# An encoder block with 32 experts: width code on fetch-block edges, jumps between widths, and the unit table inside the attention stage

### Which function is being tuned?

```python
logits = (hf @ w_router) + b_router
top_val, top_idx = lax.top_k(logits, TOP_K)          # 4 of 32
gates = jax.nn.softmax(top_val, axis=-1)
...
def expert_block(args):
    tok, e = args
    xb = hf[tok]
    act = _clamped_swiglu(xb @ w_gate_up[e] + b_gate_up[e])   # 1024 -> 2 x 1024 -> 1024
    return act @ w_down[e] + b_down[e]
...
out = jnp.zeros((n_tok, D)).at[sorted_tok].add(sorted_gate[:, None] * y_sorted)
```

### What was edited?

The table of units, the bias transposes and their constants are worked out in phase_b: the bias loads and transposes in the last cycles of its tile loop, the counts when the last tile's mask is there, the rest behind the tile loop. The slot numbers and tokens of unit 0 and the first two weight slots are requested at the end of phase_b. In phase_c, TensorE's code is a body for each width, each begun on the edge of a fetch block (nc.body), and the end of a unit reads the next unit's width and branches to that body. The test for the second block's width starts from width 128 on (SECOND). The arithmetic of the table is moved as it was. The other parts of the diff are the same code at its new place.

```diff
+def by_width(eng, width, some, body):
+
+    if len(some) == 1:
+        return body(some[0][1])
+    half = len(some) // 2
+    with eng.If(width < some[half][0]):
+        by_width(eng, width, some[:half], body)
+    with eng.Else():
+        by_width(eng, width, some[half:], body)
+
+
+def field_of(eng, m, field, unit, most):
+    return eng.value_load(m.tab[0:1, field * P:(field + 1) * P][:, bass.ds(unit, 1)], min_val=0, max_val=most)
+
+
+def slots_of(nc, m, d, unit, n):
+
+    pool = nc.gpsimd
+    first = field_of(pool, m, 1, unit, E * SEQ - UNIT)
+    pool.dma_start(m.idx[:], d.slots[bass.ds(first, UNIT), :].rearrange("(b p) c -> p b c", p=P)).then_inc(m.idx_in, 16)
+    pool.wait_ge(m.idx_in, n)
+
+
+def gather(nc, m, d, unit):
+
+    def some(b, n=P):
+
+        nc.gpsimd.indirect_dma_start(m.xg[0:n, b, :], None, d.h[:],
+                                     bass.IndirectOffsetOnAxis(ap=m.idx[0:n, b, 0:1], axis=0)).then_inc(m.xg_in[b], 16)
+
+    some(0)
+    width = field_of(nc.gpsimd, m, 2, unit, len(WIDTHS) - 1)
+    by_width(nc.gpsimd, width, SECOND, lambda n: some(1, max(n - P, FEW)))
...
+    r = Map(nc, wide + 4 * SLOT_BYTES)
+    m.cnt, m.nun, m.cum, m.one, m.le, m.tmp, m.ef = (r.put(x, [P, E]) for x in ("cnt", "nun", "cum", "one", "le", "tmp", "ef"))
+    m.widths = r.put("widths", [P, len(WIDTHS) - 1])
+    m.fit = r.put("fit", [P, len(WIDTHS) - 1])
+    m.classes = r.put("classes", [P, len(WIDTHS)])
+    m.upto = r.put("upto", [P, len(WIDTHS)])
+    m.row = r.put("row", [P, 1])
+    m.tcol = r.put("tcol", [P, 8])
+    m.nint = r.put("nint", [1, len(WIDTHS) + 1], I32)
+    m.lane, m.keyd, m.below, m.perm = (r.put(x, [P, P]) for x in ("lane", "keyd", "below", "perm"))
+    m.tab = r.put("tab", [1, P * FIELDS], I32)
+    m.bg = r.put("bg", [P, E * FS])
+    m.bl = r.put("bl", [P, E * FS])
+    m.bd = r.put("bd", [P, E * KD])
+    m.rawg = r.put("rawg", [P, 2, 2 * P])
+    m.rawd = r.put("rawd", [P, 2, P])
+    m.table_end = r.at
...
+            def biases():
+                sp.wait_ge(sc_v[HEADS - 1], TILES)
+                rows_ = d.b_gate_up.rearrange("e (j c) -> (e j) c", j=FS)
+                sp.dma_start(m.rawg[:], rows_.rearrange("(r p) c -> p r c", p=P)).then_inc(raw_in, 16)
+                rows_ = d.b_down.rearrange("e (j c) -> (e j) c", j=KD)
+                sp.dma_start(m.rawd[:], rows_.rearrange("(r p) c -> p r c", p=P)).then_inc(raw_in, 16)
+
             run(sp, {"project_b": lambda i, tile: load_x(i, tile) if i == 0 else None, "project_x": project_x,
-                     "scale_r": scale_r, "query": lambda i, tile: carry(i, tile) if i == 1 else None})
+                     "scale_r": scale_r, "query": lambda i, tile: carry(i, tile) if i == 1 else None},
+                biases, TILES + 1)
...
+            sp.wait_ge(tab_v, 1)
+            sp.wait_ge(m.idx_in, 16)
+            e = field_of(sp, m, 0, 0, E - 1)
+            for i in range(2):
+                expert_weights(sp, m, d, i, e).then_inc(m.c_w[i], 16)
...
+            def table_consts():
+
+                pool.wait_ge(sc_v[HEADS - 1], TILES)
+                pool.sem_inc(met_p, 1)
+                nc.gpsimd.iota(m.row[:], [[0, 1]], base=0, channel_multiplier=1, allow_small_or_imprecise_dtypes=True).then_inc(t_consts, 1)
...
+            pool.wait_ge(h3_out, 16 * TILES)
+            pool.wait_ge(tab_v, 1)
+            slots_of(nc, m, d, 0, 16)
+            gather(nc, m, d, 0)
...
+                if tile.last:
+                    pe.wait_ge(bias_v, 1)
+                    nc.tensor.matmul(att[:, 0:E], m.ones[:], m.seen[:], start=True, stop=False)
+                    nc.tensor.matmul(att[:, 0:E], m.ones[:], mask[:], start=False, stop=True).then_inc(cnt_mm, 1)
...
+                pe.wait_ge(yaT_v, TILES)
+                pe.wait_ge(raw_in, 32)
+                for r in range(2):
+                    nc.tensor.transpose(att[:, r * P:(r + 1) * P], m.rawg[:, r, 0:2 * P:2], m.ident[:])
+                    nc.tensor.transpose(att[:, 512 + r * P:512 + (r + 1) * P], m.rawg[:, r, 1:2 * P:2], m.ident[:])
+                    last = nc.tensor.transpose(att[:, 1024 + r * P:1024 + (r + 1) * P], m.rawd[:, r, :], m.ident[:])
+                last.then_inc(braw_mm, 1)
...
+            pe.wait_ge(key_v, 1)
+            nc.tensor.matmul(att[:, 512:512 + P], m.ones[:], m.keyd[:], start=True, stop=True).then_inc(key_mm, 1)
+            nc.tensor.matmul(att[0:1, 1024:1024 + len(WIDTHS)], m.ones[:, 0:1], m.upto[:], start=True, stop=True).then_inc(key_mm, 1)
+            pe.wait_ge(perm_v, 1)
+            for f in range(FIELDS):
+                last = nc.tensor.matmul(att[0:1, 1536 + f * P:1536 + (f + 1) * P], m.tcol[:, FIELD[f]:FIELD[f] + 1], m.perm[:],
+                                        start=True, stop=True)
+            last.then_inc(tab_mm, 1)
...
+                dve.wait_ge(braw_mm, 1)
+                nc.vector.tensor_copy(m.bg[:], att[:, 0:2 * P])
+                nc.vector.tensor_scalar(m.bl[:], att[:, 512:512 + 2 * P], 1.0, None, ALU.add)
+                nc.vector.tensor_copy(m.bd[:], att[:, 1024:1024 + 2 * P]).then_inc(bias_v, 1)
...
+            dve.wait_ge(cnt_mm, 1)
+            dve.wait_ge(t_consts, 7)
+            nc.vector.tensor_copy(m.cnt[:], att[:, 0:E])
...
         def _(sp):
-            rows = d.b_gate_up.rearrange("e (j c) -> (e j) c", j=FS)
-            sp.dma_start(rawg[:], rows.rearrange("(r p) c -> p r c", p=P)).then_inc(raw_in, 16)
-            rows = d.b_down.rearrange("e (j c) -> (e j) c", j=KD)
-            sp.dma_start(rawd[:], rows.rearrange("(r p) c -> p r c", p=P)).then_inc(raw_in, 16)
-
             count = n_units(sp)
             e = expert_of(sp, 0)
-            for i in range(SLOTS):
-                if i == 2:
-                    for b in range(UB):
-                        sp.wait_ge(xg_in[b], 16)
+            for b in range(UB):
+                sp.wait_ge(xg_in[b], 16)
+            for i in range(2, SLOTS):
                 expert_weights(sp, m, d, i, e).then_inc(w_in[i], 16)
             with sp.Fori(1, count) as u:
                 e = expert_of(sp, u)
...
-            slots_of(0, 16)
-            fetch(0, 16)
+            pool.wait_ge(xg_in[0], 16)
+            pool.wait_ge(xg_in[1], 16)
+            pool.sem_inc(met_p, 1)
             nc.gpsimd.tensor_copy(mid[:], idx[:]).then_inc(mid_p, 1)
             pool.wait_ge(mid_p, 1)
-            slots_of(1, 32)
+            slots_of(nc, m, d, 1, 32)
+            pool.sem_inc(met_p, 1)
             pool.wait_ge(x_tr[2], 1)
...
                 if n <= P:
-                    with pe.If(width_of(pe, u1) < WIDTHS.index(P) + 1):
+                    with pe.If(next_width < WIDTHS.index(P) + 1):
                         turn_x(2, u1, 1)
                         turn_x(3, u1, 1)
...
+            pe.wait_ge(zero_p, 1)
+            count = n_units(pe)
+            at = pe.alloc_register("unit_at")
+            pe.reg_mov(at, 0)
+            entry = nc.cur_bb
+
+            def go(width, own, following, name):
+
+                here = [(k, f"width{k}") for k in own] + [(following, f"on_{name}")] * (following < len(WIDTHS))
+                for k, body in here + [(k, f"width{k}") for k in range(following + 1, len(WIDTHS))]:
+                    pe.br_eq(width, k, on_true=body, on_false=f"{name}_not{k}")
+                    nc.switch_bb(f"{name}_not{k}")
+                pe.br("no_more")
+                if following < len(WIDTHS):
+                    nc.switch_bb(f"on_{name}", parent=entry)
+                    pe.addr_align(bass.FETCH_BLOCK_INSTRUCTIONS, offset=0, max_nops=0)
+                    pe.br(f"width{following}")
+
+            go(width_of(pe, 0), (), 0, "first")
             for c, n in enumerate(WIDTHS):
-                begin, end = units_upto(pe, c - 1), units_upto(pe, c)
-                with pe.If(begin < end):
-                    with pe.Fori(begin, end) as u:
-                        u1, u2 = pe.snap(u + 1), pe.snap(u + 2)
-                        w1, w2 = pe.snap(16 * u + 16), pe.snap(16 * u + 32)
-                        unit(n, u, u1, w1, (u2, w2))
+                with nc.body(f"width{c}", parent=entry, valid_engines=[pe.engine]):
+                    u = pe.snap(at, min_val=0, max_val=MAX_UNITS - 1)
+                    u1, u2 = pe.snap(u + 1), pe.snap(u + 2)
+                    w1, w2 = pe.snap(16 * u + 16), pe.snap(16 * u + 32)
+                    next_width = width_of(pe, u1)
+                    unit(n, u1, w1, (u2, w2), next_width)
+                    pe.reg_add(at, at, 1)
+                    pe.br_lt(at, count, on_true=f"again{c}", on_false="no_more")
+                    nc.switch_bb(f"again{c}")
+                    go(next_width, (c,), c + 1, f"past{c}")
+            nc.switch_bb("no_more", parent=entry)
             turn_last(n_units(pe) + 1)
```

More of the change, by code:

```diff
@@ L67, in expert_weights @@
     return eng.dma_start(m.w[i][:], src.rearrange("(k p) n -> p k n", p=P))
+NARROW = (96, 112)
+WIDTHS = NARROW + tuple(range(P, UNIT + 1, 8))
```

(223 more changed lines are left out.)

19 lines of the change are left out of this document (1 added, 18 removed).

### What did one profiled run look like?

How to read it: one execution, slowest core, us unless ns; L and a number is a source line. 1 busy time by engine, 2 the same in 40 slices (tenths; PEclk the granted TensorE clock), 3 DMA queues, 4 the chain that set the end, 5 groups by cost and what they waited for, 6 DMA issues and landing times.

```text
span 2660.7 us, 54322 instructions
## 1 busy us (share of the span) xinstructions
PE 2434.2 (91%) x22047; PEld 2129.7 (80%) x22048; DVE 931.3 (35%) x2550; ACT 589.8 (22%) x1425; POOL 269.5 (10%) x328
## 2 busy tenths in 40 slices
PE   7999996899999739998887999999999999999975
PEld 4777773566665429997887999999999998999975
DVE  1232323344443324553433434434333332322211
ACT  2121211333333203322122122221221121111101
POOL 0000001011111011111101101111011000100000
PEclk9999997999999859998998999999999999999987
DMA  8400005000100149999887888888888776766520
GB/s 298 63 8 16 0 1 208 24 33 32 52 36 32 40 177 376 369 369 359 276 282 275 280 290 293 293 285 281 271 280 261 260 260 206 236 219 231 183 54 16
DMA packets 239936, 500.43 MB, mean 188 GB/s; under 512 B 16768, under 2 KB 19352, under 8 KB 239792
## 3 DMA queue, kind: packets, MB, share of 16 engines
q1 hardware_dynamic: 223568, 452.90, 47.3%
q0 software_dynamic: 16224, 45.34, 8.3%
HBM read 460.58 MB, written 33.42 MB: 186 GB/s over the span
## 4 chain that ended last, share of the span: by engine, by line
PE 59%; issue 4%; DMA 1%; DVE 0%; POOLq 0%; POOL 0%; DVEq 0%; ACT 0%; ACTq 0%
PE c_gu L1424 37%; PE c_gu L1444 18%; PE c_y L1398 2%; PE c_tr L1391 2%; DMA idx<-slots 0%; DMA xg<-h_rows,idx 0%; POOL out L1315 0%; PE c_tr L1384 0%; POOLq L1236 0%; DVE xT L1599 0%; DVE c_y L1530 0%; PE c_y L1380 0%; DVE y L1607 0%; POOLq L1244 0%; PE c_y L1372 0%
## 5 line engine op out<-in xcount | busy, mean ns | idle before, releaser
L1424 PE MATMUL c_gu<-xT,w 128*64 128x96 f32 (+10 forms) x11264 | 993.1, 277 | 77.5 <-issue 77.5
L1424 PEld LDWEIGHTS c_gu<-xT,w 128*64 128x64 f32 (+1 forms) x11264 | 981.0, 168 | 84.7 <-issue 84.0
L1444 PE MATMUL c_gu<-aT,w 128*64 128x96 f32 (+10 forms) x5632 | 492.5, 273 | 0.8 <-issue 0.8
L1444 PEld LDWEIGHTS c_gu<-aT,w 128*64 128x64 f32 (+1 forms) x5632 | 476.9, 161 | 7.3 <-issue 5.0
L1517 ACT ACTIVATE sg<-g 128x256 f32<-128x256 f32 x256 | 106.7, 417 | 943.3 <-DVE g L1620 943.3
L1607 DVE TENSOR_SCALAR y<-c_y,cur 128x512 f32<-128x512 f32 x128 | 93.3, 749 | 620.8 <-PE c_y L1398 620.1
L1620 DVE TENSOR_SCALAR g<-c_gu,bg 128x256 f32<-128x256 f32 x256 | 123.9, 484 | 397.7 <-PE c_gu L1424 390.5
L1522 ACT ACTIVATE yT<-c_gu,bd 128x256 f32<-128x256 f32 x256 | 121.2, 473 | 333.0 <-PE c_gu L1444 333.0
L310 PE MATMUL a_cv<-hT,w_in_sb 128*128 128x128 f32 x1536 | 176.6, 277 | 1.3 <-DVE hT L469 1.3
L310 PEld LDWEIGHTS a_cv<-hT,w_in_sb 128*128 128x128 f32 x1536 | 175.2, 194 | 1.6 <-DVE hT L469 1.6
L1311 POOL DMA_INDIRECT xg<-h_rows,idx x66 | 63.5, 962 | 833.6 <-PE c_tr L1391 766.4
(11 more groups left out here) (266 smaller groups left out, 1834.0 us busy)
## 6 DMA issues: line engine op xcount, KB each, us to landing
w<-in_w_gate_up SPq DMA_DIRECT2D x128, 2048.0 KB, 9.7
w<-in_w_down SPq DMA_DIRECT2D x64, 2048.0 KB, 9.3
xin<-in_x SPq DMA_DIRECT2D x16, 512.0 KB, 3.8
w_in_sb<-in_w_in SPq DMA_DIRECT2D x1, 6144.0 KB, 18.0
w_xkv_sb<-in_w_xkv SPq DMA_DIRECT2D x2, 2048.0 KB, 14.0
w_in_sb<-in_w_in SPq DMA_DIRECT2D x1, 4096.0 KB, 30.0
w_out_sb<-in_w_out SPq DMA_DIRECT2D x1, 4096.0 KB, 25.8
xin<-xin SPq DMA_DIRECT2D x8, 512.0 KB, 2.9
```

The costliest lines, as they stand in the source:

```text
L1424: last = nc.tensor.matmul(gup[at:at + m_, j % 4, half * UNIT:half * UNIT + n], w[i][:, k, c + 2 * at + half:c + 2 * (at + m_):2], xT[:, k, ...
L1444: last = nc.tensor.matmul(gup[at:at + m_, i % 4, 0:n], w[s_][:, k, c + at:c + at + m_], aT[:, k, 0:n], start=(k == 0), stop=(k == FS - 1))
```

### How long did it take before?

| | |
|---|---|
| median of 3 runs | 2663.58 us (2660.28 to 2664.13) |
| the profiled execution | 2662.29 us, span 2660.7 us |
| TensorE matmul busy | 2434.2 us, 91% of the span |
| TensorE weight load busy | 2129.7 us (beside the matmuls) |
| VectorE, ScalarE, GpSimd busy | 931.3, 589.8, 269.5 us |
| mean granted TensorE clock | 0.954 |
| chain of waits, by engine | PE 59%, issue 4%, DMA 1% |

### What was predicted before the run?

The prediction took the expert stage to be bound by TensorE, busy about nine tenths of it. From 2663.6 us it took 24 us for the turn and 52 us for the code, giving 2588 us, range 2562 to 2620.

### Faster or slower?

New time over old: 0.9617, so faster.

The changed kernel takes 2560.45 us (median; 2559.39 to 2562.05), the kernel before 2662.69 us in the same comparison: ratio 0.9617, 95% interval 0.9601 to 0.9634, 102.2 us less.

The account below looks back on a forecast made before the run.

Parts of the forecast that it names:

- the pairs are fetches and go: 112-column width: five pairs of TensorE waits, 4.18 and 4.66 us, are code fetched again; a start on an edge saves 45 us.
- The jumps between widths: Expert stage, TensorE code: straight jumps over widths without units leave about 4 us each, some nine jumps; saves 5 to 10 us.
- the other 45 us of waits: TensorE issue waits outside the 112-column pairs, 17.6 and 12.5 us among them, read as jumps over widths without units.
- the fear that they would become dear: Widths that follow each other, almost free before the change, may come to pay 4 us per jump too.
- The turn between the stages: Attention to experts: last slot scatter to first expert matmul falls from 46.2 to about 22 us, saving about 24 us.
- The way to the other side: Added branches make bodies too long; 32 units each pay the 8.8 us pair, about 2832 us; chance of slower 0.04.

### Why the forecast had the direction right and the saving too small

**The main cause.** TensorE's code for 112-column units lay so in its fetch blocks that each of the five returns to its top read the whole body again: 45 packets of the instruction queue over the five returns, against one with the change. That cost 42.9 us of waiting and 12.4 us of matmul time at a lowered clock, 55 of the 102 us, and both went with the place of the code. With the change in full and only this body moved to slot 216, the kernel took 2620.45 us against 2560.45; at slot 100, 2559.03 us; with the old kernel's loops put on block edges and nothing else changed, 2614.95 us against 2661.31. The rest of the gain is about 31 us of waits where TensorE's code jumps over widths without units, and 16 us at the turn from attention to experts. The Trainium skill, page "Runtime: NRT & Kernel Launch", section "Instruction fetch mechanics", gives TensorE's instruction memory as 2048 instructions, refilled in blocks of 256. The size fits here: seven spanned blocks (an estimate from about 1,600 instructions) and one ahead make eight and stay, eight and one ahead do not. The same section says that a taken branch to a target outside a two-page window forces a fetch. The traces differ from that: behind its first return a body of seven blocks read nothing (no packet of the instruction queue in five units), so the measurement decides for the larger store.

**That the pairs are fetches and go: right, with the reason only half so.** The forecast took the pairs of waits at each return of the 112-column code for code fetched again, expected a start on a block edge to end them, and credited 45 us; 42.9 us of the waiting went. But the edge itself is not what counts: with the body at slot 100 it was as fast (2559.03 us). What counts is how many blocks it spans.

**The jumps between widths: the term that was mis-sized most, and the step that failed.** The forecast left nine jumps at 4 us each, and so took only 5 to 10 us off the other 45 us of waits. The saving there was 27 us. Seven of the ten changes between the eleven widths in use go to the next width; they stayed at 1 us or less or did not show, as before the change. Only the three that skip widths show, with waits of 3.6, 3.1 and 2.6 us against 6.2, 4.9 and 17.6 before, and the step from the last unit to the final transposes went from 12.5 to 1.3 us. These four places give 30.6 us; the new end of a unit takes almost 4 us back. In all, the issue waits before expert matmuls and final transposes fell from 90.8 to 19.7 us, with 1.3 us of another cause at the end: 70 us, where 52 were forecast. The 17.6 and 12.5 us stood at three skipped widths each. Around the 17.6 us wait the instruction queue started six packets (2530.5 to 2549.3 us of the kernel before), around the 2.6 us wait of the changed kernel one (2458 to 2462.3 us). So the rows speak for the walk through skipped code, each piece of it fetched, as the cost; no run had the straight jumps alone. The profile before showed the cheap neighbours (waits of about 1 us), and the fear that they would become dear had no row behind it.

**The clock: a term that was missing.** The forecast counted idle time alone. Matmul busy time fell too, from 2434.2 to 2417.7 us with the same matmuls, 15.5 of these 16.5 us in the expert stage and most of it in the 112-column gate and up group (162.3 to 149.9 us). In a unit looked at closely the granted clock was 0.50 for the 9 us that began at the end of its first wait, then 1.00; without the pairs it was 1.00 for the whole unit. With the body at slot 216 the unit's clock was 0.90 again. The Trainium skill, page "TensorE: Matmul & The Clock Gate", section "What's actually happening", says that the array falls to 1.2 GHz when idle and returns to 2.4 GHz under work; the trace agrees, with 0.50 behind 4.3 us of idle and 1.00 in a later stretch of 14 us that was all matmuls. With 42.9 us of waiting 12.4 us of matmul time went, so a microsecond of such waiting cost 1.3.

**The turn between the stages: over-counted by 8 us.** The forecast was 22 us from the last scatter's issue to the first expert matmul, 24 us saved. It is 27.8 us (940.3 to 968.1), and that scatter itself is issued 2.5 us later than before (940.3 against 937.8 us). By steps: the slot read starts 6.9 us behind the last scatter's issue, where 4 us for the landing and some issuing were allowed; the scatter landed in 3.5 us, but the table was ready only after 5.2, so the work moved beside the scatters still came last. The slot read takes 2.5 us, about as forecast. From the first gather's issue to the first transposes it is 11.6 us, where 7 were allowed for the gather with part of the barrier under it. That overlap did not come about: the second gather, issued 1.4 us behind the first, landed after 6.5 us, GpSimd's drain before the barrier ended 1.7 us after that landing, and the transposes began 3.7 us after it. In the kernel before the gap behind the last issue was 8.9 us too (938.7 to 947.6), but of other parts: 3.7 us until the last scatter had landed and 5.2 us behind it. From the transposes to the first matmul it is 6.8 us instead of 5.5. With the old width code beside the new table the saving was 14.7 us by time.

**The sum.** Against the forecast: 18 us more of waits removed, 15.5 us of matmul time at the clock, 8 us less in the turn, together 25 us; and the kernel before measured 0.9 us less in this comparison than the 2663.6 us that the forecast began with. That is 26 of the 27.5 us between 2588 and 2560.5. The way to the other side, bodies grown too long to stay, did not come about: a start at slot 100, which adds as much as 100 instructions would, still fits.

**What stays open.** The straight jumps were not run alone. What is left after the edges (46.4 us) and the table (14.7 us) is 102.2 - 61.1 = 41 us. The rows give 31 us of waits ahead of the three skipped-width groups and the end (41.2 to 10.6 us), the 9 us that the old jumps cost more on block edges, and some microseconds of clock, less about 4 us for the new end of a unit. Why the old jumps over one skipped width went from about 5 to 10 us on edges was not examined; in the wait ahead of width 200 the instruction queue started two packets there, and one before. That GpSimd's drain waits for the gathers is read from the times of one trace each, and no run moved a gather to the other side of the barrier.

### What carries over to other kernels?

Where an engine's loop shows waits with cause issue at each return, a few microseconds long and at a fixed number of instructions after the top, look at the instruction queue in that stretch: packets in every round mean that the body no longer stays resident, and its place in the fetch blocks may be what decides, so count the blocks it spans. Price idle time on TensorE with the lowered clock behind it, by comparing the same matmul's mean in units with and without the wait. When a transfer moves ahead of a barrier, do not count on the barrier running under it: look in the trace for when the last transfer landed, and how long after it the first instruction behind the barrier began (here 5.2 us before and 3.7 us after). When work moves beside other work, look which of the two then comes last.

### What did the runs show of the hardware?

- TensorE's sequencer kept a loop of about 1,600 instructions over its returns with no fetch (0 packets in five units), as long as it spanned seven blocks of 256 (an estimate from the instruction count); with eight, nine packets of about 16 KB (0.15 MB) were read each round, and only two waits showed, at the top, of 4.18 and 4.66 us or 5.21 and 2.77 us. The later packets were read while matmuls ran.
- The second wait of a pair moves with the code: 12 matmul records behind the first in the kernel before, 17 with the body at slot 216. The distance fits the start of the next block: slot 216 leaves 40 instructions, 17 matmuls and 17 weight loads with a few waits and register operations.
- The same 112-column matmul took 259 to 260 ns with its body resident and 270 to 271 ns without, at a granted clock of 1.00 and 0.90.
- The first work behind the barrier began 5.2 us after the last GpSimd transfer had landed in the kernel before (942.4 to 947.6 us) and 3.7 us after it in the changed kernel (957.6 to 961.3 us); GpSimd's drain took 3.2 and 8.3 us.
